# Latent sample attention: SyncE issues all page loads, and GpSimd packs the rope columns of four pages for one transpose

## What was changed

SP reads 16 page numbers for each set instead of 12 and issues all 16 page transfers; ACT reads none and issues none. GpSimd, otherwise idle in the stage, copies the 32 rope columns of the four pages of a group side by side into a tile `pk` of 128 columns. One transpose of that tile then takes the place of four transposes of 96 columns, so that four transposes and one copy out of PSUM (on DVE) serve a whole set, in place of sixteen transposes and four copies (two on DVE, two on ACT). The rope part of the scores becomes sixteen matmuls of 128 columns against `qr4`, which holds the rope queries at four different heights over zeros, in place of four matmuls of 512 columns.

```diff
@@ -798,7 +798,6 @@
     GP = 4
     NSG = NPAGE // (4 * GP)
     NN = DB * NSG
-    AHEAD = 2
     with ExitStack() as ctx:
         ctx.callback(nc.all_engine_barrier)
         def sb(name, shape):
@@ -806,12 +805,14 @@
 
         pg = sb("ms_pg", [P, NPAGE, ROW])
         kT = sb("ms_kT", [P, 3, 2, 2, 512])
-        rT = sb("ms_rT", [P, 3, 2, 512])
+        pk = sb("ms_pk", [P, 2, 4, GP * ROPE])
+        rT = sb("ms_rT", [P, 2, 512])
         p = sb("ms_p", [P, 2, 512])
         pT = sb("ms_pT", [P, 2, 512])
         mask = sb("ms_mask", [NQ, DT])
         q = sb("ms_q", [P, 2, 2, NQ])
         qr = sb("ms_qr", [P, 2, NQ])
+        qr4 = sb("ms_qr4", [P, 2, GP, NQ])
         knew = sb("ms_knew", [P, 2, DT])
         new = sb("ms_new", [DT, 2, ROW])
         sn = sb("ms_sn", [NQ, DT])
@@ -835,7 +836,7 @@
         wv = sb("ms_wv", [P, 2, MW])
         s_w = cleared(nc, ctx, "ms_s_w")
         s_v = cleared(nc, ctx, "ms_s_v")
-        names = ["new0", "new1", "q", "tr", "evD", "evA", "sc", "mx", "exp", "en", "pv", "dv", "cm", "wx", "ww", "oc", "zero", "fin"]
+        names = ["new0", "new1", "q", "tr", "evD", "evA", "sc", "mx", "exp", "en", "pv", "dv", "cm", "wx", "ww", "oc", "zero", "fin", "pk"]
         S = {n: cleared(nc, ctx, "ms_s_" + n) for n in names}
         s_group = [cleared(nc, ctx, f"ms_s_group{i}") for i in range(4 * NSG)]
         SP, AC = mybir.EngineType.SP, mybir.EngineType.Activation
@@ -852,7 +853,9 @@
 
         def pair_fills(r):
             for g in range(2):
-                order.extend([(("k0", r, g), "D"), (("k1", r, g), "A"), (("r", r, g), "AD"[g])])
+                order.extend([(("k0", r, g), "D"), (("k1", r, g), "A")])
+            if r % 2:
+                order.append((("r", r // 2), "D"))
 
         for m in steps:
             b, h = divmod(m, NSG)
@@ -918,10 +921,10 @@
 
                 for m in range(NN):
                     b, h = divmod(m, NSG)
-                    pages = numbers(SP, b * NPAGE + 3 * GP * h, 3 * GP)
+                    pages = numbers(SP, b * NPAGE + 4 * GP * h, 4 * GP)
                     if m >= NSG:
                         sp.wait_ge(S["pv"], m - NSG + 1)
-                    for g in range(3):
+                    for g in range(4):
                         fetch(sp, m, g, pages[GP * g:GP * (g + 1)])
                     if m == 0:
                         sp.dma_start(mask[:], a["c_mla_new"]).then_inc(s_w, 16)
@@ -945,27 +948,30 @@
                             for j in range(GP):
                                 t = nc.tensor.transpose(bank[:, f, j * P:(j + 1) * P], pg[:, GP * slot + j, k * P:(k + 1) * P], c["ident"][:])
                             t.then_inc(S["tr"], 1)
-                        f = ring.fill(pe, S, ("r", r, g))
-                        for j in range(GP):
-                            t = nc.tensor.transpose(bank[:QD, f, j * P:(j + 1) * P], pg[:, GP * slot + j, ROW - QD:ROW], c["ident"][:])
+                    if half:
+                        pe.wait_ge(S["pk"], 4 * (m + 1))
+                        f = ring.fill(pe, S, ("r", m))
+                        for g in range(4):
+                            t = nc.tensor.transpose(bank[:, f, g * P:(g + 1) * P], pk[:, m % 2, g, :], c["ident"][:])
                         t.then_inc(S["tr"], 1)
 
                 def score(m):
                     b = m // NSG
                     for r in (2 * m, 2 * m + 1):
                         for g in range(2):
-                            for part in ("k0", "k1", "r"):
+                            for part in ("k0", "k1"):
                                 ring.wait_emptied(pe, S, (part, r, g))
+                    ring.wait_emptied(pe, S, ("r", m))
                     if m >= 2:
                         pe.wait_ge(S["exp"], m - 1)
-                    for k in range(3):
+                    for k in range(2):
                         for x in range(4):
                             r, g = 2 * m + x // 2, x % 2
-                            o = bank[x * NQ:(x + 1) * NQ, 4 + m % 2, :]
-                            if k < 2:
-                                t = nc.tensor.matmul(o, q[:, b % 2, k, :], kT[:, r % 3, g, k, :], start=k == 0, stop=False)
-                            else:
-                                t = nc.tensor.matmul(o, qr[:QD, b % 2, :], rT[:QD, r % 3, g, :], start=False, stop=True)
+                            nc.tensor.matmul(bank[x * NQ:(x + 1) * NQ, 4 + m % 2, :], q[:, b % 2, k, :], kT[:, r % 3, g, k, :], start=k == 0, stop=False)
+                    for j in range(GP):
+                        for x in range(4):
+                            o = bank[x * NQ:(x + 1) * NQ, 4 + m % 2, j * P:(j + 1) * P]
+                            t = nc.tensor.matmul(o, qr4[:, b % 2, j, :], rT[:, m % 2, x * P:(x + 1) * P], start=False, stop=j == GP - 1)
                     t.then_inc(S["sc"], 1)
 
                 def new_scores(b):
@@ -1060,28 +1066,24 @@
                                              start=k == 0, stop=k == 1)
                 t.then_inc(S["tr"], 1)
 
+            @block.gpsimd
+            def _(pool):
+                for m in range(NN):
+                    for g in range(4):
+                        slot = 4 * (m % NSG) + g
+                        pool.wait_ge(s_group[slot], 16 * GP * (m // NSG + 1))
+                        if m >= 2:
+                            pool.wait_ge(S["tr"], ring.place["r", m - 2] + 1)
+                        nc.gpsimd.tensor_copy(pk[:, m % 2, g, :].rearrange("p (j r) -> p j r", r=ROPE), pg[:, GP * slot:GP * (slot + 1), KVL:ROW]).then_inc(S["pk"], 1)
+
             @block.scalar
             def _(act):
-                pages = None
-
-                def late(m):
-                    nonlocal pages
-                    b, h = divmod(m, NSG)
-                    if h == 0:
-                        pages = numbers(AC, b * NPAGE + 3 * GP * NSG, GP * NSG)
-                    if m >= NSG:
-                        act.wait_ge(S["pv"], m - NSG + 1)
-                    fetch(act, m, 3, pages[GP * h:GP * (h + 1)])
-
                 def latents(r):
                     for g in range(2):
                         f = ring.full(act, S, ("k1", r, g))
                         if r >= 3:
                             act.wait_ge(S["sc"], (r - 3) // 2 + 1)
                         nc.scalar.activation(kT[:, r % 3, g, 1, :], bank[:, f, :], ACT.Copy).then_inc(S["evA"], 1)
-                        if g == 0:
-                            f = ring.full(act, S, ("r", r, g))
-                            nc.scalar.activation(rT[:QD, r % 3, 0, :], bank[:QD, f, :], ACT.Copy).then_inc(S["evA"], 1)
 
                 def exponent(m):
                     b, h = divmod(m, NSG)
@@ -1102,8 +1104,6 @@
                     ring.wait_emptied(act, S, ("nM", b))
                     nc.scalar.activation(w[:], nm[:, b % 2, :], ACT.Exp, bias=nM[:], scale=-1.0).then_inc(S["ww"], 1)
 
-                for m in range(AHEAD):
-                    late(m)
                 for m in steps:
                     b, h = divmod(m, NSG)
                     if inside(m + 1):
@@ -1116,8 +1116,6 @@
                         latents(2 * m + 3)
                     if inside(m):
                         exponent(m)
-                    if m >= 0 and inside(m + AHEAD):
-                        late(m + AHEAD)
 
             @block.vector
             def _(dve):
@@ -1130,14 +1128,19 @@
                         if r >= 3:
                             dve.wait_ge(S["sc"], (r - 3) // 2 + 1)
                         V.tensor_copy(kT[:, r % 3, g, 0, :], bank[:, f, :]).then_inc(S["evD"], 1)
-                        if g:
-                            f = ring.full(dve, S, ("r", r, g))
-                            V.tensor_copy(rT[:QD, r % 3, 1, :], bank[:QD, f, :]).then_inc(S["evD"], 1)
+                    if r % 2:
+                        m = r // 2
+                        f = ring.full(dve, S, ("r", m))
+                        if m >= 2:
+                            dve.wait_ge(S["sc"], m - 1)
+                        V.tensor_copy(rT[:, m % 2, :], bank[:, f, :]).then_inc(S["evD"], 1)
 
                 def queries(b):
                     for k in range(2):
                         V.tensor_copy(q[:, b % 2, k, :].rearrange("p (h t) -> p h t", t=DT), qlat[:, k, :, b * DT:(b + 1) * DT])
                     V.tensor_copy(knew[NOPE:QD, b % 2, :], krT[NOPE:QD, SEQ + b * DT:SEQ + (b + 1) * DT])
+                    for j in range(4):
+                        V.tensor_copy(qr4[ROPE * j:ROPE * (j + 1), b % 2, j, :].rearrange("p (h t) -> p h t", t=DT), qrope[NOPE:QD, :, b * DT:(b + 1) * DT])
                     V.tensor_copy(qr[NOPE:QD, b % 2, :].rearrange("p (h t) -> p h t", t=DT), qrope[NOPE:QD, :, b * DT:(b + 1) * DT]).then_inc(S["q"], 1)
 
                 def new_maximum(b):
@@ -1203,7 +1206,8 @@
                 V.memset(qr[:NOPE], 0.0).then_inc(S["zero"], 1)
                 V.memset(knew[:NOPE], 0.0).then_inc(S["zero"], 1)
```

(3 more changed lines are left out.)

## The program it belongs to

```python
def mla_core(q_lat, q_rope, ckv, krope, qpos, kpos):
    s = (jnp.einsum('bqhc,bkc->bhqk', q_lat, ckv)
         + jnp.einsum('bqhr,bkr->bhqk', q_rope, krope)).astype(jnp.float32) * MLA_SCALE
    s = jnp.where(kpos[None, None, None, :] <= qpos[None, None, :, None], s, -jnp.inf)
    p = jax.nn.softmax(s, axis=-1).astype(ckv.dtype)
    return jnp.einsum('bhqk,bkc->bqhc', p, ckv)

# sample: 8 heads, 8 requests, 4 new tokens
mla_past = cache_mla[li, page_table].reshape(db, PAST_LEN, MLA_KV_LORA + MLA_ROPE)
```

## Where the time went without the edit

| what | value |
|---|---|
| time, median of 3 runs | 3305.0 us (3301.87 to 3306.06) |
| the profiled execution's own time | 3311.88 us |
| its span in the trace | 3310.1 us |
| mean granted TensorE clock | 0.914 |
| first to last page transfer issued by SP | 595.3 to 970.5 us |
| PE busy, 800 to 850 us | 47.53 of 50 us |
| DMA moved, 800 to 850 us | 199 GB/s, share 0.68 |
| PE span of one steady set (start to start, 799.08 to 810.10 us) | 11.02 us |
| four rope transposes of 96 columns (one group) in steady work | 0.60 us |
| rope products of one set (four matmuls of 512 columns) | 1.04 us |

### Its profile

The page is one execution under the profiler, slowest core; times in us unless marked ns, Lnnn a source line. Parts: engine busy times, 40 slices in busy tenths (PEclk is TensorE's granted clock), DMA queues, the critical chain, the costliest instruction groups (busy, mean ns, idle before and its releaser), DMA issues. The chain is left out here.

```text
span 3310.1 us, 75832 instructions
## 1 busy us (share of the span) xinstructions
PE 2873.9 (87%) x28710; PEld 1935.4 (58%) x28710; DVE 1246.8 (38%) x3269; ACT 899.0 (27%) x2155; POOL 145.2 (4%) x151
## 2 busy tenths in 40 slices
PE   6999889799994569799978999799999996877868
PEld 4555555566663534455548999767676764555534
DVE  2111455354446521110100000075757574656523
ACT  1101444343331010101000000065646463434400
POOL 0000000000006200000000000000000000111100
PEclk9999999899997589899987999798989897988979
DMA  4001000566653132511026666300000003666532
GB/s 166 24 11 43 1 1 1 179 201 196 199 154 35 26 124 71 204 42 45 32 72 212 206 206 206 86 21 2 2 2 2 2 2 93 203 205 199 184 135 87
DMA packets 312626, 321.07 MB, mean 97 GB/s; under 512 B 72404, under 2 KB 289796, under 8 KB 311945
## 3 DMA queue, kind: packets, MB, share of 16 engines
q1 hardware_dynamic: 233494, 243.35, 24.2%
q10 hardware_dynamic: 78772, 72.88, 7.3%
HBM read 289.08 MB, written 30.27 MB: 96 GB/s over the span
## 5 line engine op out<-in xcount | busy, mean ns | idle before, releaser
L2115 PE MATMUL bank<-cm_pg,cm_phi 64*64 64x64 f32 x8192 | 303.8, 330 | 2.7 <-issue 2.6
L2115 PEld LDWEIGHTS bank<-cm_pg,cm_phi 64*64 64x64 f32 x8192 | 297.2, 162 | 6.4 <-issue 5.1
L2441 ACT ACTIVATE np_p<-bank,np_nmax 128x640 f32<-128x640 f32 (+7 forms) x256 | 179.5, 701 | 222.8 <-DVE np_nmax L2496 221.4
L1966 PE MATMUL bank<-op_w,op_hT 128*128 128x512 f32 (+3 forms) x576 | 225.4, 552 | 0.0
L2380 PEld LDWEIGHTS bank<-kv,np_pT 128*64 128x64 f32 x4224 | 147.1, 140 | 88.2 <-ACT np_pT L2450 43.1
L2380 PE MATMUL bank<-kv,np_pT 128*64 128x64 f32 x4224 | 182.8, 231 | 2.3 <-ACT np_pT L2450 2.2
L2496 DVE TENSOR_REDUCE np_nmax<-bank 128x1 f32<-128x640 f32 (+7 forms) x256 | 181.2, 708 | 8.8
L315 PE MATMUL bank<-ev_hT,ev_w 128*128 128x384 f32 (+1 forms) x576 | 176.8, 467 | 6.1 <-ACT zaT L258 6.1
L2366 PE MATMUL bank<-ident,np_p 128*128 128x128 f32 x1056 | 176.9, 293 | 3.5 <-ACT np_pcT L2461 2.8
L1966 PEld LDWEIGHTS bank<-op_w,op_hT 128*128 128x128 f32 (+1 forms) x576 | 104.1, 182 | 117.6 <-issue 106.7
L2450 ACT ACTIVATE np_pT<-bank 128x512 f32<-128x512 f32 (+3 forms) x384 | 160.8, 459 | 37.9 <-PE bank L2366 37.9
(11 more groups left out here) (510 smaller groups left out, 4280.8 us busy)
## 6 DMA issues: line engine op xcount, KB each, us to landing
ms_pg<-cache_mla SPq DMA_DIRECT2D x384, 144.0 KB, 2.8
ns_pg<-cache_nsa_kv SPq DMA_DIRECT2D x384, 128.0 KB, 2.7
cm_pg<-cache_nsa_kv ACTq DMA_DIRECT2D x256, 128.0 KB, 4.3
cm_pg<-cache_nsa_kv SPq DMA_DIRECT2D x256, 128.0 KB, 3.6
ms_pg<-cache_mla ACTq DMA_DIRECT2D x128, 144.0 KB, 2.6
ns_pg<-cache_nsa_kv ACTq DMA_DIRECT2D x128, 128.0 KB, 3.0
ev_w<-w_in_even SPq DMA_DIRECT2D x8, 768.0 KB, 10.2
op_w<-w_in_odd SPq DMA_DIRECT2D x24, 256.0 KB, 6.5
```

What stands on the lines that cost most here:

```text
L1966: t = nc.tensor.matmul(bank[:n, f, 0:hi - lo], hT[:, i // 3 % 2, k, at:at + n], w[:, k, NW + lo:NW + hi], start=k == 0, stop=k == KD - 1)
L2115: t = nc.tensor.matmul(out(blk)[kind * HD:(kind + 1) * HD], phi[blk * BLK:(blk + 1) * BLK, kind, x, :], rows(kind, blk, x), start=x == 0, ...
L2441: nc.scalar.activation(p[:, u % NPS, :width(u)], scores_ps(u)[:, :width(u)], ACT.Exp, bias=nmax[:, u % NST:u % NST + 1], accum_out=den[:, ...
```

## Forecast, written ahead of the run

SP's serial reading and issuing was taken to bound the stage, at 13.8 us a set against PE's 11.0. +99 us of issuing, less 34 of waits and 3 for quicker loads, gave 3305 + 62 = 3367 us, range 3335 to 3388.

## Measured

Slower: a run takes 2.6% more time than it did.

The changed kernel takes 3387.61 us (median of 4 runs, 3372.59 to 3396.33), beside 3303.43 us for the kernel before, timed with it. The ratio is 1.0255, with a 95% interval of 1.0224 to 1.0285: 74 to 94 us slower. The profiled execution took 3389.83 us, with a span of 3388.1 us, 78.0 us more than the span of before.

A forecast was written before the change was run, and what follows sets the result against it.

The forecast's parts named there:

- SP was nearly as loaded as PE before: Page stage, kernel before: PE 11.0 us a set, SP about 10.7 us, SP waiting only 34.1 us for released pages.
- a set would cost SP 16 x 0.53 us of issuing and 5.3 us of reading, 13.8 us: SP's queue after the change: 13.8 us a set, above PE's 11.0, so SP sets the pace throughout.
- a set cost SP about 10.7 us before: SP's queue before the change: 12 pages issued in 6.4 us, plus a 4.2 us gap reading the next 12 numbers.
- The sum: SP's page issuing: 32 sets x (13.8 - 10.7) = +99 us, less 34 us of vanishing waits, +65 us at the last page.
- the next stage's loads, issued by SP behind the last page, pass the shift on: Stage end: SP's last issue, 43 us after its last page, passes the shift through whole; quicker loads give -3 us.
- PE's saving and GpSimd's copies are off the path: Page stage: PE's saving of about 1.3 us a set does not count; GpSimd's copies have 13 us a set.
- the strongest way to the other side: SP's issues and gap mostly shared transfer load: SP near 10 us a set, kernel about 3275 us; faster by over 0.2%: 0.07.

## Looking back

### Why the prediction was right, and short in size

The main cause: SP has to read 16 page numbers and issue 16 transfers for every set of pages, one after the other, and that takes it 14.2 us, where PE needed 11.0 us before and 9.8 with the packing, seen where the numbers were read only once and PE was the limit. Moving the issuing to SP alone, with nothing of the packing, made the kernel 3383.25 us; the whole change is 3387.61. The same change with the range test of the numbers left out took 3252.04 us.

Forecast were 3367 us and a range of 3335 to 3388. Measured were 3387.61, so the mechanism was right, but the number lies in the range by 0.4 us, and that much is luck. The steps, one by one:

- That SP was nearly as loaded as PE before. Right. It had 10.8 us of its own work a set, and waited for released pages only 34.1 us in the whole stage. With the packing alone, which relieves PE, the kernel gained 34 us (3273.64 against 3307.64) and then SP waited no more for pages.
- That a set would cost SP 16 x 0.53 us of issuing and 5.3 us of reading, 13.8 us. Right in both terms. The issuing of a set took 8.6 us on average (8.5 forecast), though by another sum: sixteen issues without a delay take 8.1 us, and single long ones, up to 1.9 us, add 14 us over the stage; what delays them is not shown. From the start of the reading to the first issue it took 5.35 us. A set came to 14.2 us all the same, because SP also issues small transfers between the sets, 0.2 us a set, which this term left out.
- That a set cost SP about 10.7 us before, so that the change adds 3.1. This difference was too small; it was 3.4 us (14.2 less 10.8). The forecast had taken the longer reading as 1.1 us, from how much later than SP's ACT's first issue came; between the sets it was 1.26 us (5.57 less 4.31), and the first page issue of the stage also came 1.2 us later, together 5 us more than forecast over 32 sets. Another 3 us are there because the two sets were not counted alike: 10.7 is 6.4 us of issuing, 4.2 of reading and 0.1 more, and 13.8 is the two terms alone.
- The sum. SP's page issues were forecast 65 us later, and came 74.2 us later: 67.9 us more of issuing, 39.2 more between the sets and 1.2 before the first, less the 34.1 us of waits. These 9 us are less than half of the 22 by which the forecast of the kernel's time (+62 us) fell short of the measured +84. The loads behind the last page gave back 1.5 us less than forecast; 5.2 us lie outside the stage, 2.9 ahead of it and 2.3 behind it, where the program is the same and which the forecast put at nothing; and the last 6 are the difference between the two profiled executions (+78.0) and the medians (+84.2).
- That the next stage's loads, issued by SP behind the last page, pass the shift on. Right. They took 41.7 us instead of 43.2, where 3 us less had been forecast. SP's last issue now ends 13 us after the stage's last computing instruction (DVE's copy of the result ends at 1076.6 us, SP's issue at 1089.8), where before the two fell together (1012.9 and 1014.1 us).
- That PE's saving and GpSimd's copies are off the path. Right. With the issuing moved but without any packing the time was the same to 4 us. The copies took 0.29 us, four to a set of 14 us.
- That the strongest way to the other side was a shared limit of the transfers, by which SP would stay near 10 us a set. It did not come: with page numbers read only once, SP's single queue carried 242 to 247 GB/s where the changed kernel used 164 to 175.

On the price of reading a number, the Trainium skill (Runtime: NRT & Kernel Launch, Instruction fetch mechanics) gives about 200 ns a register for such a load, which that page describes as coming from HBM. Here the numbers lie on chip, in `pages`, and the trace shows 0.97 us for 16 and 0.75 us for 12, about 55 ns for each further number; what made the reading long was the range test behind it, 0.26 us a number, of which the page does not speak.

Of issuing from several engines the Trainium skill (DMA: Bandwidth & Descriptors, Issuing engines are not separate DMA queues) says that it "will only save the time on the sequencer it takes to initiate the DMA, which is usually small relative to the DMA itself". The first half agrees with this case: one queue moved the pages as fast as PE could take them. The second holds for one transfer by itself, 0.51 us of issuing beside a median of 2.6 us from issue to landing, but not for a stream of them: a page cost SP 0.51 us of issuing and 0.33 of reading, 0.84 us, while its 147,456 bytes at the 242 to 247 GB/s that this queue carried take 0.60 us. This is why the second issuing engine was worth 76 us without the packing (3383.25 against 3307.64 us) and 114 us with it (3387.61 against 3273.64).

### What to carry to other kernels

An engine that only issues transfers can be the bottleneck without ever showing as busy. Count what it does for each unit of work, from the lengths of its issue runs and the gaps between them, and set it beside the busiest engine's time for that unit; a queue that waits for nothing is the sign. Before transfers are taken from a second issuing engine, look at what stands in the gaps: here 0.26 us for each page number went into a range test, and without it one engine nearly kept up with PE (10.2 us a set against 9.8) and the kernel came out 52 us faster than the kernel before (3252.04 against 3304.0), instead of 84 us slower.

### What the runs showed of the hardware that was not expected

- One queue, fed by one engine, moved 242 to 247 GB/s in transfers of 144 KB while PE was busy throughout; the two queues of the kernel before had moved 187 to 217 GB/s in windows of 50 us.
- An issue costs SP 0.51 us where the source address is worked out for it and 0.47 where it stands ready, as a constant or in a register (8.13, 7.48 and 7.46 us for sixteen). The issue instruction itself shows as 0.33, 0.43 and 0.38 us (medians): what goes from beside it comes back in part inside it.
- GpSimd copies 128 x 128 float32 numbers, taken in four runs of 32 a partition, in 0.29 us. It was idle, and four such copies replaced twelve of sixteen transposes a set; no engine waited for them, not even in the kernel with the numbers read once, where PE was busy all the time.
- Sixteen score products of 128 columns, four side by side, took 1.06 us, beside 1.04 us for four products of 512 columns in the kernel before: the smaller pieces cost PE next to nothing.

```profile
859.81 1.06 PE L974 MATMUL bank<-ms_rT,ms_qr 128*32 128x128 f32 x32
```
